# Other SBUF addresses for the operands of TensorE's dense stages

## The diff under test

In the first layer both activations of the dense stages, upper and lower, begin 128 bytes further on in `h_hi` and `h_lo`; in the second layer only the lower ones do. Chunks stay 1,024 bytes apart. `b_hi` and `b_lo` get rows of 320 floats of which 288 are used, so that their chunks lie 1,280 instead of 1,152 bytes apart. The tensors allocated behind them in the same region move by 2,048 bytes. Instructions, their order and their waits stay.

```diff
--- before.py
+++ after.py
@@ -111,8 +111,8 @@
         x = sb("x", [P, C, T], F32, front)
         z = sb("z", [P, 7 * C, T], F32, front)
         t_op = sb("t_op", [P, C, T], F32, front)
-        b_hi = sb("b_hi", [P, C, T], F32R, front)
-        b_lo = sb("b_lo", [P, C, T], F32R, front)
+        b_hi = sb("b_hi", [P, C, 320], F32R, front)[:, :, 0:T]
+        b_lo = sb("b_lo", [P, C, 320], F32R, front)[:, :, 0:T]
         ext = sb("ext", [P, C, EXT], F32, front)
         root = sb("root", [P, T], F32, front)
         mixer = ExitStack()
@@ -151,8 +151,15 @@
         act_s = sb("act_s", [P, PICKS], F32)
         total = sb("total", [P, BLOCKS], F32)
 
-        prompt_hi = h_hi[:, :, :].rearrange("p c t -> p (c t)")[:, 0:C * SEQ].rearrange("p (c t) -> p c t", c=C)
-        prompt_lo = h_lo[:, :, :].rearrange("p c t -> p (c t)")[:, 0:C * SEQ].rearrange("p (c t) -> p c t", c=C)
+        def spaced(tensor, at, stride, n):
+
+            rows = tensor[:, :, :].rearrange("p c t -> p (c t)")
+            return [rows[:, at + k * stride:at + k * stride + SEQ] for k in range(n)]
+
+        prompt_hi = [spaced(h_hi, 32, 256, C), spaced(h_hi, 0, 256, C)]
+        prompt_lo = [spaced(h_lo, 32, 256, C), spaced(h_lo, 32, 256, C)]
+        mixed_hi = [spaced(h_hi, 32, 256, 4), spaced(h_hi, 0, 256, 4)]
+        mixed_lo = [spaced(h_lo, 32, 256, 4), spaced(h_lo, 32, 256, 4)]
         copies = ring2[:, 0, :].rearrange("p (c k) -> p c k", c=C)
         hots = [hot_a, hot_b]
         ring = [ring2[:, 0, :], ring2[:, 1, :], ring_c[:, :]]
@@ -631,7 +638,7 @@
                 for c in range(C):
                     step(Q_Q + 1 + c // 4, c % 4)
                     act.wait_ge(t_ok, L * T_OPS + (3 * C + c + 1))
-                    upper(prompt_hi[:, c, :], t_op[:, c, 0:SEQ])
+                    upper(prompt_hi[L][c], t_op[:, c, 0:SEQ])
                 for b in range(PER_BLOCK):
                     a = act.activation(copies[:, :, b * DEC:b * DEC + DEC], t_op[:, :, SEQ:T], ACT.Copy)
                 a.then_inc(copies_ok, 1)
@@ -676,7 +683,7 @@
                     act.activation(ps[:, j, 0:SEQ], ps[:, j, 0:SEQ], ACT.Gelu_apprx_tanh).then_inc(au_ok, 1)
 
                 def mat_upper(e, j):
-                    act.activation(prompt_hi[:, j, :], unit_ap(mat, e), ACT.Copy).then_inc(m_hi, 1)
+                    act.activation(mixed_hi[L][j], unit_ap(mat, e), ACT.Copy).then_inc(m_hi, 1)
 
                 def rest_of_ones(u, j):
                     if j == 2:
@@ -1049,7 +1056,7 @@
                     normalised(2, c, x)
                     ahead(Q_Q + 1 + c // 4, c % 4)
                     dve.wait_ge(op_hi, L * PREPS + (6 * C + c + 1))
-                    dve.tensor_tensor(prompt_lo[:, c, :], t_op[:, c, 0:SEQ], prompt_hi[:, c, :].bitcast(F32),
+                    dve.tensor_tensor(prompt_lo[L][c], t_op[:, c, 0:SEQ], prompt_hi[L][c].bitcast(F32),
                                       ALU.subtract).then_inc(op_lo, 1)
                 for j in range(4):
                     evacuate(Q_Q + 3, j, z[:, 12 + j, :], root[:, :])
@@ -1214,7 +1221,7 @@
 
                 def mat_lower(e, j):
                     dve.wait_ge(m_hi, L * KEYS + e + 1)
-                    dve.tensor_tensor(prompt_lo[:, j, :], unit_ap(mat, e), prompt_hi[:, j, :].bitcast(F32),
+                    dve.tensor_tensor(mixed_lo[L][j], unit_ap(mat, e), mixed_hi[L][j].bitcast(F32),
                                       ALU.subtract).then_inc(m_lo, 1)
 
                 dve.wait_ge(m_hi, L * KEYS + 1)
@@ -1593,14 +1600,14 @@
                             pe.wait_ge(evac, e0 + i * 4 + (4 * Q_U + j + 1))
                             pe.wait_ge(hi, u0 + i * 4 + (4 * Q_U + j + 1))
                             for c in range(C):
-                                with_upper(out, j, c * P, prompt_hi[:, c, :], prompt_lo[:, c, :], c == 0)
+                                with_upper(out, j, c * P, prompt_hi[L][c], prompt_lo[L][c], c == 0)
                             pe.wait_ge(lo_half, L * LOWS + i * 4 + (j + 1))
                             for c in range(C // 2):
-                                m = with_lower(out, j, c * P, prompt_hi[:, c, :], False)
+                                m = with_lower(out, j, c * P, prompt_hi[L][c], False)
                             m.then_inc(mm_half, 1)
                             pe.wait_ge(lo, u0 + i * 4 + (4 * Q_U + j + 1))
                             for c in range(C // 2, C):
-                                m = with_lower(out, j, c * P, prompt_hi[:, c, :], c == C - 1)
+                                m = with_lower(out, j, c * P, prompt_hi[L][c], c == C - 1)
                             m.then_inc(mm, 1)
 
                 fine_segment(0, U_TOP + 1)
@@ -1658,8 +1665,8 @@
                             pe.wait_ge(lo, u0 + q * 4 + (j + 1))
                         for tile in range(TILES):
                             at = slice(tile * P, tile * P + P)
-                            m_up = m_first[:, 0, at] if first else prompt_hi[:, j, at]
-                            m_low = m_first[:, 1, at] if first else prompt_lo[:, j, at]
+                            m_up = m_first[:, 0, at] if first else mixed_hi[L][j][:, at]
+                            m_low = m_first[:, 1, at] if first else mixed_lo[L][j][:, at]
                             out = ps[:, 4 + 2 * tile + half, :]
                             wh = w_hi[:, j % 2, half * 512:half * 512 + 512]
                             wl = w_lo[:, j % 2, half * 512:half * 512 + 512]
```

## The computation

```python
for i in range(2):
    z = rmsnorm(x, ln1) @ w_in                 # 1024 -> 7168
    x = x + mixer(z, w_a, w_b, w_o)            # gMLP and short convolution
    # 16384 experts, 8 heads, top 16 of each head
    h = rmsnorm(x, ln2)
    g, eid = routing(h @ w_q, k1, k2)
    x = x + sum_k(g[k] * gelu(u_tab[eid[k]] . h) * v_tab[eid[k]])
    x = x + sigmoid(rmsnorm(x, ln3) @ w_pg) * (p[i] @ w_ple)
y = rmsnorm(x, ln_f)
```

## The kernel as it stood

| what | value |
|---|---|
| time, median of 3 runs | 2256.78 us (2256.52 to 2257.42) |
| the profiled execution's own time | 2256.85 us |
| its span | 2255.1 us |
| TensorE busy | 99% |
| VectorE, ScalarE, GpSimd busy | 76%, 60%, 38% |
| granted TensorE clock, mean | 0.999 |
| fine stages' matmuls (256 columns) in each half of the span | 3 x 1024 |
| expert stage's matmuls (512 columns) in each half | 3 x 508 |
| matmuls on `b_hi`, `b_lo` (288 columns) in each half | 3 x 576 |

### Profiler output for the unedited kernel

The page is one execution under the profiler, slowest core; times in us unless marked ns, Lnnn a source line. Parts: engine busy times, 40 slices in busy tenths (PEclk is TensorE's granted clock), DMA queues, the critical chain, the costliest instruction groups (busy, mean ns, idle before and its releaser), DMA issues.

```text
span 2255.1 us, 49289 instructions
## 1 busy us (share of the span) xinstructions
PE 2234.5 (99%) x15792; PEld 2101.2 (93%) x15792; DVE 1702.7 (76%) x3283; ACT 1353.2 (60%) x2705; POOL 855.3 (38%) x766
## 2 busy tenths in 40 slices
PE   8999999999999999999999999999999999999998
PEld 8999999999999888888999999999999998888887
DVE  6556769965888788788874567699578888887887
ACT  6544545567777655555764545555677775555555
POOL 3100108888777222121031001188877771211110
PEclk9999999999999999999999999999999999999999
DMA  6444454555444788788554445455554448887873
GB/s 222 161 142 168 169 172 162 183 178 185 151 156 158 251 312 313 278 306 296 173 188 163 141 167 185 140 184 182 181 177 152 155 158 282 305 325 268 306 276 138
DMA packets 127141, 462.94 MB, mean 205 GB/s; under 512 B 14704, under 2 KB 14864, under 8 KB 126288
## 3 DMA queue, kind: packets, MB, share of 16 engines
q1 hardware_dynamic: 106416, 385.20, 47.4%
q0 software_dynamic: 20640, 76.68, 11.6%
HBM read 457.87 MB, written 3.95 MB: 205 GB/s over the span
## 4 chain that ended last, share of the span: by engine, by line
PE 97%; DVE 2%; issue 1%; ACT 0%; POOLq 0%; POOL 0%; DVEq 0%; ACTq 0%
PE ps L1428 21%; PE ps L1433 20%; PE ps L1429 20%; PE ps L1666 10%; PE ps L1668 10%; PE ps L1667 10%; PE ps L1622 1%; PE ps L1623 1%; PE ps L1581 1%; PE ps L1544 0%; DVE w_lo L867 0%; POOLq L316 0%; DVE h_lo L906 0%; PE ps L1546 0%; PE ps L1527 0%
## 5 line engine op out<-in xcount | busy, mean ns | idle before, releaser
L390 POOL TENSOR_TENSOR w_lo<-raw,w_hi 128x512 fp32r<-128x512 f32 x508 | 645.8, 1293 | 268.1 <-ACT w_hi L491 165.9
L1428 PE MATMUL ps<-h_hi,w_hi 128*128 128x256 f32 (+1 forms) x2592 | 661.5, 291 | 9.8 <-DVE h_lo L848 7.8
L1429 PE MATMUL ps<-h_lo,w_hi 128*128 128x256 f32 (+1 forms) x2592 | 649.7, 286 | 0.0
L1428 PEld LDWEIGHTS ps<-h_hi,w_hi 128*128 128x128 f32 x2592 | 494.4, 191 | 11.1 <-issue 8.9
L1429 PEld LDWEIGHTS ps<-h_lo,w_hi 128*128 128x128 f32 x2592 | 494.8, 191 | 0.2
L469 ACT ACTIVATE w_hi<-raw 128x1024 fp32r<-128x1024 f32 x334 | 351.5, 1052 | 190.9 <-PE ps L1433 190.0
L1236 DVE TENSOR_TENSOR w_lo<-raw,w_hi 128x512 fp32r<-128x512 f32 x504 | 347.6, 690 | 120.4 <-ACT w_hi L717 82.6
L867 DVE TENSOR_TENSOR w_lo<-raw,w_hi 128x1024 fp32r<-128x1024 f32 x208 | 256.5, 1233 | 186.6 <-ACT w_hi L469 185.6
L1666 PE MATMUL ps<-w_hi,h_hi 128*128 128x512 f32 x1016 | 395.2, 389 | 0.0
L1668 PE MATMUL ps<-w_hi,h_lo 128*128 128x512 f32 x1016 | 395.2, 389 | 0.0
L1667 PE MATMUL ps<-w_lo,h_hi 128*128 128x512 f32 x1016 | 395.2, 389 | 0.0
(11 more groups left out here) (225 smaller groups left out, 2972.0 us busy)
## 6 DMA issues: line engine op xcount, KB each, us to landing
raw<-stream SPq DMA_DIRECT2D x730, 512.0 KB, 3.3
bias<-bias_in POOLq DMA_DIRECT2D x2, 1152.0 KB, 6.8
x_keep<-x POOLq DMA_DIRECT2D x2, 1152.0 KB, 5.4
x<-x_keep POOLq DMA_DIRECT2D x2, 1152.0 KB, 10.0
x<-x_in SPq DMA_DIRECT2D x4, 288.0 KB, 5.3
y_out<-t_op SPq DMA_DIRECT2D x4, 288.0 KB, 2.1
ws<-ws_in POOLq DMA_DIRECT2D x2, 512.0 KB, 4.1
ring<-u_rows,rows POOLq DMA_INDIRECT x44, 6.0
```

The source lines that it names most:

```text
L390: return pool.tensor_tensor(w_lo[:, k % 2, lo_col:hi_col], raw[:, k, lo_col:hi_col], w_hi[:, k % 2, lo_col:hi_col].bitcast(F32), ALU.subtract)
L1428: pe.matmul(out, wh, rhs_hi, start=first, stop=False)
L1429: pe.matmul(out, wh, rhs_lo, start=False, stop=False)
```

## Expected

TensorE, busy for 2234.5 of 2255.1 us, was taken to bound the kernel. Gains of 2.9 to 3.9, 1.4 to 1.9 and 1.6 to 2.2 us summed to 5.9 to 8.0 us, giving 2250 us, range 2234 to 2262.

## On the chip

Change in run time: +0.54%.

The changed kernel takes 2268.93 us (median; 2268.78 to 2270.53) against 2256.82 us before in the same comparison: 12.1 us more, ratio 1.0054 with a 95% interval of 1.0043 to 1.0065. It is slower, by more than the 0.2% that the prediction's chances go by.

A forecast was written before the change was run, and what follows sets the result against it.

The forecast's parts named there:

- the prediction's chances: Whole kernel: faster by over 0.2% 0.52, within 0.2% 0.32, slower 0.16.
- a fixed 13.3 ns per matmul: Every TensorE matmul: the time left after 0.417 ns a column, from steps of 256 and 512 columns.
- the moved tensors are the stationary side: Expert stage, 256 units of 12 matmuls (696 us): nothing counted for the moved activations.
- The prediction's way to the other side: Moving reads and the next weight load collide, adding 1.4 to 1.9 ns instead, for 2264 us; slower had chance 0.16.
- the 1.4 to 1.9 ns of the projection: Second projection: part of a matmul's fixed cost said to depend on where the operand lies.
- The premise: Second projection: upper-weight matmuls at 131.9 ns, lower at 133.8, read as placement cost; whole 1,024 bytes pays in full.
- the split into upper and lower steps: Fine units: sixteen upper steps each lose 1.4 to 1.9 ns; b units: eight lower steps may be freed.
- The fine stages: First layer's 128 units gain 2.9 to 3.9 us; the second layer's gain half, 1.4 to 1.9 us.
- The second projection: 144 units on the b operand: new chunk distance may free eight lower steps, saving 1.6 to 2.2 us.

## Looking back

### Why the prediction was wrong: the stationary side counts too

The prediction said 2250 us, faster, within 2234 to 2262 us. It read from the trace that a fixed 13.3 ns per matmul depends in part on where operands lie, expected the moving operands of the fine stages (units of 24 matmuls of 256 columns) and of the second projection (units of 24 matmuls of 288 columns on `b_hi` and `b_lo`) to gain from the move, 5.9 to 8.0 us in all, and counted nothing for the expert stage. The kernel became 12.1 us slower.

**The main cause.** In the expert stage the moved activations are the stationary operand, the one that a weight load brings in before the other one moves past it, and their distance from the moving weights sets the time of each step. Moved by 128 bytes, the stationary activations made a unit of 12 matmuls of 512 columns take 2788.6 ns (both moved, first layer) and 2773.3 ns (only the lower ones moved, second layer) instead of 2720.0 ns. Over 128 units a layer that is 8.7 and 6.8 us, together 15.5 us. With the expert stage's activations alone put back to their old place the changed kernel took 2255.47 us instead of 2268.93; with them alone moved the old kernel took 2272.67 us instead of 2256.97. With weights and activations moved by the same 128 bytes the old kernel took 2257.16 us, and a unit took 2720.0 ns: the distance costs, not the address, as far as one common shift shows it.

**The step that failed** is that the expert stage was put at nothing because there "the moved tensors are the stationary side". No reason stood behind it. TensorE was busy for the whole of the expert stage, so whatever lengthens its steps lengthens the kernel, and the stage measured 68.6 and 53.3 ns more a unit, 15.5 us in all. The only evidence for a sensitive operand was the second projection, and that was a relation between two operands, not a property of the moving one. The loads themselves did not outgrow their room: one took 188 ns before and after, in a step of 226.7 ns before. It was the matmuls whose mean rose, from 389 to between 392 and 396 ns. The prediction's way to the other side, moving reads and the next weight load in each other's way, came nearest, with 2264 us; but it priced a step at the 1.4 to 1.9 ns of the projection, and in the expert stage of the first layer it was 5.7 ns a matmul (68.6 ns over 12).

The kernel before held a hint. The first unit of its expert stage in each layer has its stationary activations in another buffer, `m_first`, and behind its first matmul the others of the unit had a mean of 394 to 395 ns where the rest of the stage had 389; their steps took 233 ns on average instead of 226.7:

```profile
L1668 PE MATMUL ps<-w_hi,m_first 128*128 128x512 f32 x8 | 3.2, 395 | 0.0
```

That this buffer's place is the reason was not shown; the unit is also the first of its stage.

**The premise was weaker than it looked.** The 131.9 against 133.8 ns of the second projection came from starts printed to a hundredth of a microsecond. To the nanosecond the same unit's sixteen upper steps took 2115 ns and its eight lower ones 1065 ns, 132.2 and 133.1 ns each, and single steps in both parts lay between 127 and 139 ns. So the trace did show steps that depend on placement, but not the split into upper and lower steps that the sum was built on.

**The fine stages** were right in sign, and the sum came out near: they gained 2.19 us in the first layer (2.9 to 3.9 expected) and 3.77 us in the second (1.4 to 1.9 expected). That the total fits is in part luck, for the split does not. In the plain units, those without routing matmuls in between, which took 2880 ns, the move of both activations gained 32 ns and the move of the lower ones alone 27 ns, not half. In the units that alternate with routing matmuls, which took 2950 ns, the move of both gained 4 ns and that of the lower ones 33. Nor do only the sixteen steps with the upper weights change: in the first layer's plain units the steps mostly run through 115, 117, 122, 120 and 119 ns over and over, across all 24. And that gain did not hold. With the expert stage's activations alone put back, the first layer's plain units took 2880 ns again, although up to there both kernels run the same instructions on the same addresses. So placement alone does not fix the speed of these steps; what selects between the two is open.

**The second projection** went the other way. Chunks 1,280 bytes apart were expected to save 1.6 to 2.2 us and cost 2.5 us: a unit takes 3200 ns, 24 x 133.3, which is just what the fine and expert steps gave for 288 columns, where chunks 1,152 bytes apart took 3180 ns. So the old distance already had a gain over that step, on both parts of the unit; the new one, a whole multiple of 256 bytes, gives it up. With the old distance put back (and the expert stage moved) the unit was at 3180 ns again.

**What is not settled** is the mechanism below the distance. In the expert stage the old distance, 256 bytes off it and 512 bytes off it (the second tile's stationary operand starts 512 bytes behind the first's) cost the same 226.7 ns a step, 64 bytes cost 233.3 ns, and 128 bytes cost 232.4 ns on average when both activations are moved. 64 bytes are 16 floats, and the 6.67 ns that they add are the time of 16 columns at the 0.417 ns a column that the difference of 256- and 512-column steps gives; with the lower activations alone moved by 32 floats a triple, the three matmuls of one product, is 13.3 ns longer, which is 32 columns. So the two reads of TensorE behave as if they had to keep a common phase that repeats after 256 bytes. This is a guess from a few distances, and no run looks inside: with both activations moved by 128 bytes a triple is 17.1 ns longer, 41 columns, which fits no multiple of 16. Writes by other engines, whose distance from the stationary operand changed as well, are unlikely to be the other party, though no run excludes them: within a unit ScalarE and VectorE write only part of the time, and every triple of the changed kernel's second layer took 693 or 694 ns. The Trainium skill ("TensorE: Matmul & The Clock Gate", Step-by-step: what each phase is for) gives TensorE two independent read ports, one for the streaming operand and one for weight loads. The steps here depend on how the two addresses stand to each other (680 ns a triple with the weights at the old distance, 693 and 697 ns at 128 bytes), so separate ports do not make the two operands' places independent. The Trainium skill ("TensorE: Matmul & The Clock Gate", Wait — 56ns, not 53.3ns?) gives 215.7 ns from start to start for 512 columns at full clock; the shortest steady step of 512 columns in this kernel is 226.7 ns at a granted clock of 1.00, and here the measurement decides.

### What to carry to other kernels

Where TensorE is busy throughout, as here, a buffer's address can be part of the step time: before a buffer is moved, list every stage that reads it, as moving and as stationary operand, since one move shortened the fine steps and lengthened the expert steps. Judge a placement by the distance between the two operands that are read together, not by either address, measure it rather than infer it (the fine steps had two speeds at one placement), and read it from start-to-start distances by stage; a busy share of 99% on both sides hides it. Put the two uses at separate places if they want different ones: with the expert stage's activations at their old place the loss was gone, though what remained of the gain, 1.5 us at a ratio of 0.9994 (0.9984 to 1.0004), can't be told from none.

### What the runs showed of the hardware

- A step of 512 columns between float32 operands took 226.7 ns with the stationary activations at their old distance from the moving weights or 256 bytes off it, 233.3 ns at 64 bytes and 232.4 ns on average at 128 bytes, at a granted clock of 1.00 in all cases.
- The cost is not paid per moved operand: three moved loads in a triple cost 17.1 ns, one moved load between two unmoved ones 13.3 ns.
- Steps can be exact for a whole stage: expert units of 2720, 2773 and 2800 ns stayed within 2 ns of these values but for one at the start of a stage, while those with both activations moved by 128 bytes varied from 2780 to 2795 ns in the changed kernel.
- The same addresses and the same instructions gave two speeds: plain fine units of the first layer with both moving operands 128 bytes off took 2848 ns in the changed kernel, and 2880 ns in the kernel that differs from it only in the stages behind.
